# The end of a convolution module reordered: means, gate rows, a modulation pair and two first taps

### Which function is being tuned?

```python
def ada_mod(cvec, w, b):                       # six vectors per layer: shift, scale, gate, twice
    m = jax.nn.silu(cvec) @ w + b              # w is (1024, 6144); two layers
    return jnp.split(m[..., None, :], 6, axis=-1)

def conformer_conv(h, pw1_w, pw1_b, dw_w, dw_b, ln_g, ln_b, pw2_w, pw2_b, axis):
    u = h @ pw1_w + pw1_b                      # (640, 1024) @ (1024, 2048)
    a, g = jnp.split(u, 2, axis=-1)
    u = a * jax.nn.sigmoid(g)
    ...
    v = depthwise_conv2d(grid, dw_w, dw_b, kh, kw).reshape(bsz, L, dm)   # 31 taps per channel
    v = jax.nn.silu(layer_norm(v, ln_g, ln_b))
    return v @ pw2_w + pw2_b

# in the trunk
hp = yp * (1 + sc_mp) + sh_mp
mp = conformer_conv(hp, *cp, axis="seq")
yp = layer_norm(ALPHA * yp + g_mp * mp, ln_mix_g[i], ln_mix_b[i])
```

### Which lines change?

In TensorE's program, the means of six chunks instead of four come ahead of the last modulation pairs, and the gate rows follow them at once, in other banks; of the last pair only the products stay ahead of the last two means, and its turns come after the variances. One modulation pair moves from ahead of chunk 5 to ahead of chunk 6, which also changes the order of the weight stream. The first taps of chunks 4 and 5 are made by VectorE instead of ScalarE. The work is the same in sum.

```diff
--- before.py
+++ after.py
@@ -47,10 +47,12 @@
 
 CONV_DVE = ((0,), (1,), (2, 3), (4, 5), (6, 7))
 CONV_ORDER = [c for cs in CONV_DVE for c in cs]
+FIRST_ACT = (2, 3, 6, 7)
 
 
 ADA_COLS = ((0, 2, 1, 3) + tuple(range(4, 12)), tuple(range(12)))
-FIRST = (["p"] + ["a"] * 4 + ["p"] * 2 + ["a", "a", "p"] * 5 + ["a"] * 10)
+PAIRS = {3: 1, 4: 1, 5: 0, 6: 2, 7: 1}
+FIRST = ["p"] + ["a"] * 4 + ["p"] * 2 + [x for c in PAIRS for x in ["a"] * (2 * PAIRS[c]) + ["p"]] + ["a"] * 10
 U_PW1 = [i for i, x in enumerate(FIRST) if x == "p"]
 _ada = [i for i, x in enumerate(FIRST) if x == "a"]
 U_ADA = (_ada[:12], _ada[12:])
@@ -356,6 +358,9 @@
         def ada_bank(L, u):
             return bank[4 if L == 0 and u in (2, 3) else 4 + u % 2]
 
+        def gate_bank(b, b0, i):
+            return (6, 7, 1, 3)[i] if b == 0 else b0 + i
+
         def gate_part(stage):
             return 16 if stage % 2 == 0 else 40
 
@@ -641,11 +646,11 @@
             def gates(b, b0=4):
 
                 L, g0 = b // 2, gate_part(b)
-                pe.wait_ge(s["mT_ready"], 96 if b == 0 else 48 * (L + 1))
+                pe.wait_ge(s["mT_ready"], 48 * (L + 1))
                 for c in range(2):
                     for h in range(2):
                         for i in range(4):
-                            ins = pe.matmul(bank[b0 + 2 * c + h][:, i * P:(i + 1) * P],
+                            ins = pe.matmul(bank[gate_bank(b, b0, 2 * c + h)][:, i * P:(i + 1) * P],
                                             mT[:, L, g0 + 4 * h + i, c:c + 1].broadcast_to([P, P]), ident,
                                             start=True, stop=True)
                         ins.then_inc(s["gate_mm"], 1)
@@ -687,8 +692,9 @@
             pw1(2)
             ada_done = 4
             for c in range(3, KC):
-                ada_pair(ada_done)
-                ada_done += 2
+                for _ in range(PAIRS[c]):
+                    ada_pair(ada_done)
+                    ada_done += 2
                 pw1(c)
             for u in range(ada_done, 20, 2):
                 ada_pair(u)
@@ -703,19 +709,23 @@
                     ins.then_inc(s["mean_mm"], 1)
 
             pe.wait_ge(s["glu_a"], 16)
-            for i in range(4):
+            for i in range(6):
                 mean_part(i)
+            gates(0)
             ada_pair(20)
-            ada_pair(22)
-            for i in range(4, KC):
+            ada_mm(1, 10)
+            ada_mm(1, 11)
+            for i in range(6, KC):
                 mean_part(i)
+            pe.wait_ge(s["gate_ready"], 4)
             for k in range(KC):
                 pe.wait_ge(s["sq_ready"], k + 1)
                 pe.matmul(bank[1][:, :], mean_w, sq[:, k % 2, 0:SAMPLE], start=(k == 0), stop=(k == KC - 1))
                 pe.matmul(bank[3][:, 0:P], mean_w, sq[:, k % 2, SAMPLE:TOK], start=(k == 0),
                           stop=(k == KC - 1)).then_inc(s["var_mm"], 1)
-            gates(0)
-            pe.wait_ge(s["gate_ready"], 4)
+            ada_tr(1, 10)
+            ada_tr(1, 11)
+            pe.wait_ge(s["mT_ready"], 96)
 
             def pw2_part(i, k, w_h, w_l):
 
@@ -1222,7 +1232,7 @@
             def gate_evac(b, b0=4):
                 for i in range(4):
                     act.wait_ge(s["gate_mm"], 4 * b + i + 1)
-                    A(gate_bc[:, i // 2, (i % 2) * 512:(i % 2 + 1) * 512], bank[b0 + i][:, :], ACT.Copy,
+                    A(gate_bc[:, i // 2, (i % 2) * 512:(i % 2 + 1) * 512], bank[gate_bank(b, b0, i)][:, :], ACT.Copy,
                       scale=1.0 if b == 0 else 1.0 / ALPHA).then_inc(s["gate_ready"], 1)
 
             def normalise(b, t):
@@ -1270,20 +1280,22 @@
                 A(out, shifted, ACT.Identity, bias=dw_b[:, c:c + 1], scale=dw_w[:, c, HALO:HALO + 1]).then_inc(s["first_tap"], 1)
 
             for c in range(3, KC):
-                ada_pair(ada_done)
-                ada_done += 2
-                if c == 6:
-                    first_taps(4)
-                    first_taps(5)
+                for _ in range(PAIRS[c]):
+                    ada_pair(ada_done)
+                    ada_done += 2
                 pw1_evac(c)
                 if c == 3:
                     first_taps(2)
                     first_taps(3)
-            for u in range(ada_done, 24, 2):
+            for u in range(ada_done, 22, 2):
                 ada_pair(u)
                 if u == ada_done:
                     first_taps(6)
                     first_taps(7)
+                if u == 18:
+                    gate_evac(0)
+            ada_row(1, 10)
+            ada_row(1, 11)
 
             def pw2_high(n):
 
@@ -1300,7 +1312,8 @@
                 if k >= 2:
                     act.wait_ge(s["var_mm"], k - 1)
                 A(sq[:, k % 2, :], v[:, k, :], ACT.Square).then_inc(s["sq_ready"], 1)
-            gate_evac(0)
+            ada_bias(1, 10)
+            ada_bias(1, 11)
             act.wait_ge(s["var_ready"], 2)
             A(rstd, rstd, ACT.Sqrt).then_inc(s["rstd_ready"], 1)
             for k in range(KC):
@@ -1810,18 +1823,17 @@
                                          prod[:, at:at + HALO * HALO].rearrange("p (a k) -> p a k", k=HALO), AX.X, ALU.add))
 
             for chunks in CONV_DVE:
-                alone = len(chunks) == 1
                 for i, c in enumerate(chunks):
                     glu(c, V, step)
                     dve.wait_ge(s["glu_sig"], CONV_ORDER.index(c) + 1)
                     seams(i, c)
-                    if alone:
+                    if c not in FIRST_ACT:
                         out, shifted = taps(c)(HALO)
                         step(V.tensor_scalar(out, shifted, dw_w[:, c, HALO:HALO + 1], dw_b[:, c:c + 1], ALU.mult, ALU.add))
                 step.sync()
                 for i, c in enumerate(chunks):
-                    if not alone:
-                        dve.wait_ge(s["first_tap"], c - 1)
+                    if c in FIRST_ACT:
+                        dve.wait_ge(s["first_tap"], FIRST_ACT.index(c) + 1)
                     at = 9 * GRID_W - HALO
                     step(V.tensor_tensor(v[:, c, at:at + 2 * HALO], v[:, c, at:at + 2 * HALO],
                                          rstd[:, 480 + 2 * HALO * i:480 + 2 * HALO * (i + 1)], ALU.add))
```

### Where does the old version spend its time?

How to read it: one execution, slowest core, us unless ns; L and a number is a source line. 1 busy time by engine, 2 the same in 40 slices (tenths; PEclk the granted TensorE clock), 3 DMA queues, 4 the chain that set the end, 5 groups by cost and what they waited for, 6 DMA issues and landing times.

```text
span 2136.4 us, 37406 instructions
## 1 busy us (share of the span) xinstructions
PE 1997.5 (94%) x16084; PEld 1260.6 (59%) x16084; DVE 1305.1 (61%) x2412; ACT 484.0 (23%) x1099; POOL 213.6 (10%) x176
## 2 busy tenths in 40 slices
PE   8999888799999999888999998998969999999994
PEld 5555367245556445487697797886743555654443
DVE  1999986354455446276784684776945445545634
ACT  3122354100000000156354245235330000000002
POOL 1000003100000000100201101111050000000000
PEclk9999799999999999989999999999979999999997
DMA  8356905999999999921134123231299999999995
GB/s 352 138 197 246 383 28 235 358 407 395 392 405 396 393 394 403 347 91 61 35 108 95 60 72 76 99 78 32 83 394 405 394 392 407 394 396 396 404 400 174
DMA packets 85557, 561.56 MB, mean 263 GB/s; under 512 B 9360, under 2 KB 14496, under 8 KB 29456
## 3 DMA queue, kind: packets, MB, share of 16 engines
q1 hardware_dynamic: 71456, 508.88, 59.5%
q0 software_dynamic: 12496, 45.05, 8.4%
q10 hardware_dynamic: 1440, 5.24, 0.6%
HBM read 522.96 MB, written 36.18 MB: 262 GB/s over the span
## 4 chain that ended last, share of the span: by engine, by line
PE 76%; DMA 10%; DVE 6%; ACT 4%; issue 2%; POOL 1%; SPq 0%; ACTq 0%; DVEq 0%; POOLq 0%
PE bank L765 17%; PE bank L767 11%; PE bank L793 5%; PE bank L797 4%; DMA scr<-w_moe 4%; PE bank L921 3%; PE bank L567 3%; PE bank L922 3%; PE bank L924 3%; PE bank L800 3%; DMA ring<-w_stream 2%; DVE scr L1834 2%; ACT scr L1567 2%; PE bank L1144 2%; PE bank L1139 2%
## 5 line engine op out<-in xcount | busy, mean ns | idle before, releaser
L1905 DVE STREAM_TRANSPOSE scr<-scr 32x256 f32<-32x256 f32 x360 | 156.7, 435 | 353.2 <-DMA scr<-h_rows,slot_i 342.7
L765 PE MATMUL bank<-scr 128*16 128x512 f32 (+1 forms) x1872 | 271.6, 592 | 1.4 <-DMA scr<-w_moe 1.3
L767 PE MATMUL bank<-scr 128*32 128x512 f32 (+1 forms) x624 | 271.4, 592 | 0.0
L765 PE MATMUL bank<-ring,scr 128*32 128x512 f32 (+1 forms) x1656 | 245.2, 600 | 1.2 <-DVE scr L2012 1.2
L767 PE MATMUL bank<-ring,scr 128*32 128x512 f32 x552 | 244.9, 600 | 0.0
L1327 ACT ACTIVATE tmp<-bank 80x512 f32<-80x512 f32 x64 | 34.5, 588 | 922.6 <-PE bank L767 922.6
L1834 DVE SCALAR_TENSOR_TENSOR scr<-scr,par 128x490 f32<-128x490 f32 (+14 forms) x240 | 176.7, 795 | 2.1
L1905 DVE STREAM_TRANSPOSE scr<-tmp 32x256 f32<-32x256 f32 x384 | 167.1, 435 | 12.2
L793 PE MATMUL bank<-scr 128*32 128x512 f32 (+1 forms) x816 | 140.5, 592 | 5.5 <-issue 2.5
L1620 POOL DMA_INDIRECT z_rows<-hT,slot_i x32 | 47.6, 1489 | 931.4 <-DVE hT L1953 931.4
L797 PE MATMUL bank<-scr 128*32 128x256 f32 x544 | 139.7, 379 | 0.0
(11 more groups left out here) (342 smaller groups left out, 4301.3 us busy)
## 6 DMA issues: line engine op xcount, KB each, us to landing
scr<-w_moe SPq DMA_DIRECT2D x172, 1024.0 KB, 25.7
ring<-w_moe SPq DMA_DIRECT2D x132, 1024.0 KB, 25.0
ring<-w_stream SPq DMA_DIRECT2D x38, 2048.0 KB, 10.2
X<-w_moe SPq DMA_DIRECT2D x40, 1024.0 KB, 25.4
hT<-w_moe SPq DMA_DIRECT2D x20, 1024.0 KB, 25.5
ln_gb<-w_moe SPq DMA_DIRECT2D x20, 1024.0 KB
ring<-w_stream SPq DMA_DIRECT2D x11, 1024.0 KB, 5.1
X<-z_rows SPq DMA_DIRECT2D x15, 512.0 KB, 6.0
```

The source lines that it names most:

```text
L765: pe.matmul(bank[b0 + i][g:g + m, :], xin[E % 2][:, k, g:g + m], w[:, i * 512:(i + 1) * 512], start=(k == 0), stop=(k == KC - 1))
L767: ins = pe.matmul(bank[b0 + i][96:96 + n, :], xin[E % 2][:, k, o:o + n], w[:, 3 * 512:4 * 512], start=(k == 0), stop=(k == KC - 1))
L1905: V.transpose(dst[q:q + 32, :, o:o + 32], src[o:o + 32, :].rearrange("p (k c) -> p k c", c=P)[:, :, q:q + 32]).then_inc(done, 1)
```

### How long did it take before?

| | us |
|---|---|
| median of 3 runs | 2135.89 |
| lowest, highest | 2134.65, 2143.69 |
| profiled execution, its own time | 2138.22 |
| its span | 2136.4 |

### What was predicted before the run?

Three engines pass on the convolution's end; delayed weights and chunks outweigh VectorE's saved 4.3 us. Centering 2 to 3 us late plus some 2 in the variances gives about 5 us: 2141 us, range 2133 to 2147.

### Did it help?

Slower: a run takes 0.79% more time than it did.

The kernel got slower: 2152.65 us (2144.58 to 2163.15 in 11 runs) against 2135.89 us, a ratio of 1.0079 with a 95% interval of 1.0064 to 1.0094. The profiled execution took 2149.18 us, with a span of 2147.0.

The account below looks back on a forecast made before the run.

Parts of the forecast that it names:

- Chunk 6 starts 6.6 us late: Modulation units ahead of chunk 6: third lands at 163.3, fourth some 5 us later, so chunk 6 starts at 172.0, not 165.4.
- VectorE's 4.3 us go: VectorE's waits of 3.69 us for ScalarE's first taps of chunks 4 and 5 and 1.48 for chunk 5 shrink by some 4.3.
- VectorE's last taps start 5 us late: End of the convolution: VectorE's last taps start at 220.5 instead of 215.5 and end 5 us later, at 263.3.
- first taps on ScalarE behind a pair that follows chunk 7: ScalarE's first taps of chunks 6 and 7 go from 211.74 to 218.4 and end at 220.2.
- Six means and the gate rows leave the end: End of the convolution: six means and the gate rows no longer stand there, listed under what gets shorter, without a separate size.
- A colder TensorE in the variances adds some 2: Variances after the centering: a colder TensorE adds some 2 us to a centering that starts 2 to 3 us late.
- The moved gate rows are worth nothing: Moved gate rows free ScalarE, but VectorE's subtraction runs to 281.9 whatever they do, so this is worth nothing.

### Why was the prediction wrong?

The prediction was 2141 us, in a range of 2133 to 2147 and with 0.10 for slower by over 0.5%. The kernel took 2152.65 us. It forecast the direction, and the wait for loads that is the larger part of the loss over the chunks, but it reckoned a third of the whole, since it left out TensorE's half clock behind that wait and a second loss at the end of the convolution.

**The main cause is the moved modulation pair.** With it, four modulation units of 2 MB stand in a row in a stream that has three buffers, so TensorE waits for the third and the fourth. With only that pair put back in its place the kernel took 2139.81 us, 1.0016 times before, instead of 1.0079: some 0.6% of the 0.8%.

**"Chunk 6 starts 6.6 us late" is the step that failed: the wait was right, the clock was left out.** It was worked out as a load of 8.76 us that begins when chunk 5 is done and another 5 us behind it, with every product at the whole clock. From the end of chunk 4 to the end of chunk 7 the kernel before takes 68.6 us and the changed one 79.6 and 80.9 in two traces: 11.0 and 12.3 us more. With six idle products in the two gaps (the identity by 128x512 into a bank that nobody reads), it is 75.6 us: 7.0 more, close to the 6.6 of the sum. The other 4.0 to 5.3 us, at least, are TensorE at half clock. The two traces of the changed kernel by themselves give an estimate: had the third unit's 16 products run in 1.9 us, the two waits would have been 2.25 + 3.7 and 2.18 + 4.0 us, some 6 in both, which leaves 5 and 6 us to half clock. In the first trace 16 products took 3.52 us instead of 1.92 after a gap of 2.25 us, and behind a second gap of 2.04 us the turns (the small products that turn the result) 3.58 instead of 1.95; in the second trace the 16 products took 2.43 us behind 2.18 and 3.64 behind 3.46; over 154 to 215 us the granted clock was 0.89 and 0.86 of full speed, and 0.99 before and 1.00 with the idle products. Half clock is 1.2 GHz of 2.4. That kernel, with work added, took 2146.37 us, 1.0039 times before; some 3.6 us of its gain lie behind VectorE's last taps, where the clock was higher too. The Trainium skill, in "TensorE: Matmul & The Clock Gate", section "HAM oscillation — how this bites in real kernels", describes this pattern: a wait for a load between groups of products lets the clock fall, and the next group starts cold. The trace agrees, with the 2.25 us wait and the 3.52 us behind it, though the waits of its example are longer, some 3 to 5 us. The price could have been read from the trace before: at its last pair 16 products take 3.64 us behind a wait of 2.31, the turns 3.58, and the next products 2.06 where 1.02 to 1.10 is usual.

**"VectorE's 4.3 us go" was right and worth nothing.** It was what the two first taps on VectorE and the later pair should save. Between the taps of chunks 2 and 3 and those of 4 and 5 VectorE spent 10.5 us before and 5.7 after. But the gain was spent at once: VectorE then stood 6.35 us for chunk 7 and 3.69 us for ScalarE's first taps. With these two taps alone on the kernel before, it took 2135.89 us, a ratio of 0.9997 (0.9984 to 1.0009).

**"VectorE's last taps start 5 us late" was short.** They started 6.5 us late in one trace and 12.3 in another, with the longer wait for chunk 7. The term that follows from it, first taps on ScalarE behind a pair that follows chunk 7, held: 3.69 us of wait in both.

**"Six means and the gate rows leave the end" was taken as free or a gain, and was a second loss.** The prediction let the second product's weights land in time and put the centering (VectorE's subtraction of the means) at 265.7 to 266.8. It started at 274.4, after a wait of 7.53 us for those weights. The six means (from 242.3, the first three at half clock) and the gate rows now run while two landed units wait in a ring of three, so the DMA engines had a share of 0.02 from 250 to 255 us and 0.37 in the next 5. With the order of the end put back (four means, both last pairs, four means, the gate rows behind the variances) that wait was 1.86 us, the time from the start of the last taps to the end of the variances 59.5 us instead of 66.4, and the kernel took 1.0056 instead of 1.0079 to 1.0087 times before (2145.77 us against 2153.68 on the same chip). With one pair alone moved ahead of the means and gate rows the DMA share was 0.98 to 1.03 from 245 to 260 us and the same time 60.3 us; the timed runs (1.0078, 1.0051 to 1.0105) can't confirm that smaller step. About half of this loss goes with the clock too: where the six means ran at the whole clock, with the moved pair put back or with idle products in the gaps, the same time was 62.4 to 63.0 us, 3 to 4 us over before instead of 7. With the moved pair put back and one pair ahead of the means as well, it was 61.1 and 62.1 us in two traces, since the weights then waited for ScalarE, which comes to them behind the rows of the last pair; the timed ratios, 1.0022 and 1.0018, were no better than with the pair put back alone.

**"A colder TensorE in the variances adds some 2" held**: from centering to the last variance 13.8 us instead of 11.0, as the first products took 2.05, 1.91 and 1.65 us instead of about 1.1.

**"The moved gate rows are worth nothing" held** as far as ScalarE goes: its square root still waited for VectorE's reciprocal.

**The size of the whole.** The first trace of the changed kernel ends its variances 13.5 us late and its span 10.6; a second trace 19.3 and 16.9, near the 16.8 us between the medians. What differs is mainly where the clock falls ahead of chunk 4, which the change doesn't touch. Counted from the end of chunk 4, the variances end 16.3 and 17.6 us late: in the first trace 11.0 over the chunks, less 1.7 that VectorE makes up between chunk 7 and its last taps, and 7.0 behind them. The changed kernel's timed runs spread over 18.6 us and those of before over 11.6. What gives 2 to 3 us back in the scan stage wasn't tried.

### What carries over to other kernels?

When loads are moved in a ring of buffers, count how many whole units follow each other: the first one over the depth of the ring begins only when the slot is used, and costs a full lone load. Price a wait of TensorE for a load as the wait plus what its work takes at half clock behind it, and look for such a place in the trace that you have; here the second was 4 to 6 us on top of 6 to 7. Work that is put ahead of a consumer holds the consumer's buffers, so an early start of one engine's work can stop the DMA, even if the engine itself has time to spare. And an engine that is made faster by 5 us brings nothing when the next thing it waits for comes at its own time.

### What did the runs show of the hardware?

I had not priced gaps as short as 2.25 and 2.04 us. In the changed kernel TensorE ran at half clock behind them, into the first products of the next chunk; with the gaps filled but for 1.45 us it ran at the whole clock. The length of a single gap does not tell: in the kernel before 16 products took 3.62 us behind a gap of 1.11 us and, soon after, 1.92 behind one of 1.28. Adding 5.7 us of idle products made the kernel faster: 1.0039 times before (2146.37 us) against 1.0079 and 1.0087 (2152.65 and 2153.68 us). Of the 7.7 and 8.9 us between the traces, 4.0 and 5.3 lie in the chunks and some 3.6 in the tail.

An idle product of the identity by 128x512 in fp32 took 0.89 us at whole clock (12.5 us for 14), and shows as two records in the trace.

A lone 2 MB load took about 7.6 to 8.8 us from the release of its buffer, and a unit in a full queue about 5 us. Over the last ten units of the kernel before the DMA engines never rest: shares of 0.97 to 1.03 from 210 to 260 us.
